# Another order for the opening stretch: modulation slabs fetched before the input, and filter spectra begun by parity

**Trace summary.** How to read it: one execution, slowest core, us unless ns; L and a number is a source line. 1 busy time by engine, 2 the same in 40 slices (tenths; PEclk the granted TensorE clock), 3 DMA queues, 4 the chain that set the end, 5 groups by cost and what they waited for, 6 DMA issues and landing times.

```text
span 1687.7 us, 18768 instructions
## 1 busy us (share of the span) xinstructions
PE 1637.9 (97%) x7182; PEld 1267.1 (75%) x7182; DVE 982.2 (58%) x1367; ACT 692.4 (41%) x1038; POOL 141.0 (8%) x150
## 2 busy tenths in 40 slices
PE   5999999999999999999999999999999999999997
PEld 1588764667788888888888787568877888888885
DVE  6985787664644324545888596665534453535352
ACT  4521465224443223335554578845434322212131
POOL 0221000152000000004000000222000100000001
PEclk9999999999999999999999999999999999999999
DMA  9544114322332243223232022335111222222221
GB/s 318 182 162 145 43 50 151 124 79 90 84 99 88 76 137 100 81 65 129 92 136 96 25 72 76 119 113 208 60 50 51 101 100 100 100 99 99 99 99 50
DMA packets 113560, 175.06 MB, mean 104 GB/s; under 512 B 3980, under 2 KB 56780, under 8 KB 112973
## 3 DMA queue, kind: packets, MB, share of 16 engines
q1 hardware_dynamic: 109724, 161.33, 28.0%
q0 software_dynamic: 3760, 12.72, 2.3%
HBM read 169.58 MB, written 4.46 MB: 103 GB/s over the span
## 4 chain that ended last, share of the span: by engine, by line
PE 83%; DVE 9%; ACT 3%; DMA 2%; issue 2%; SPq 1%; DVEq 0%; ACTq 0%
PE bank L888 16%; PE bank L890 16%; PE bank L889 16%; PE bank L925 6%; PE bank L926 6%; PE bank L930 5%; PE bank L1179 2%; PE bank L1194 2%; PE bank L1118 1%; PE bank L1130 1%; PE bank L1048 1%; PE bank L1324 1%; DMA weight_slots<-in_w_mod 1%; PE bank L1409 1%; PE bank L1384 1%
## 5 line engine op out<-in xcount | busy, mean ns | idle before, releaser
L3214 POOL TENSOR_TENSOR arena<-arena 128x512 f32<-128x512 f32 (+1 forms) x56 | 75.9, 1363 | 954.5 <-ACT arena L1626 951.2
L890 PE MATMUL bank<-hx_hi,weight_slots_lo 128*128 128x512 f32 x320 | 124.8, 390 | 0.0
L3169 DVE TENSOR_TENSOR weight_slots_lo<-weight_slots,weights_hi 128x2048 fp32r<-128x2048 f32 x30 | 67.4, 2289 | 93.8 <-ACT weights_hi L2307 93.8
L2307 ACT ACTIVATE weights_hi<-weight_slots 128x2048 fp32r<-128x2048 f32 x30 | 55.9, 1909 | 160.1 <-DMA weight_slots<-in_w_up 116.1
L1595 ACT ACTIVATE weights_hi<-weight_slots 128x2048 fp32r<-128x2048 f32 (+2 forms) x46 | 77.2, 1724 | 93.5 <-DMA weight_slots<-in_ffn_w_down 58.2
L889 PE MATMUL bank<-xn_lo,weights_hi 128*128 128x512 f32 x288 | 112.1, 389 | 0.0
L888 PE MATMUL bank<-sq_hi,weights_hi 128*128 128x512 f32 x256 | 99.6, 389 | 0.0
L889 PE MATMUL bank<-sq_lo,weights_hi 128*128 128x512 f32 x256 | 99.6, 389 | 0.0
L890 PE MATMUL bank<-sq_hi,weight_slots_lo 128*128 128x512 f32 x256 | 99.6, 389 | 0.0
L1581 ACT ACTIVATE arena<-bank 128x512 f32<-128x512 f32 (+2 forms) x107 | 53.2, 537 | 101.5 <-PE bank L890 46.5
L2348 DVE TENSOR_TENSOR weight_slots_lo<-weight_slots,weights_hi 128x2048 fp32r<-128x2048 f32 (+2 forms) x36 | 70.4, 1992 | 28.3 <-ACT weights_hi L1595 28.2
(11 more groups left out here) (443 smaller groups left out, 4071.0 us busy)
## 6 DMA issues: line engine op xcount, KB each, us to landing
weight_slots<-in_w_in SPq DMA_DIRECT2D x24, 1024.0 KB, 7.3
weight_slots<-in_ffn_w_up SPq DMA_DIRECT2D x22, 1024.0 KB, 6.4
weight_slots<-in_w_up SPq DMA_DIRECT2D x16, 1024.0 KB, 6.7
weight_slots<-in_w_down SPq DMA_DIRECT2D x16, 1024.0 KB, 6.2
weight_slots<-in_w_mod SPq DMA_DIRECT2D x14, 1024.0 KB, 9.5
arena<-in_w_mod POOLq DMA_DIRECT2D x32, 256.0 KB, 3.3
weight_slots<-in_w_out SPq DMA_DIRECT2D x8, 1024.0 KB, 7.5
weight_slots<-in_w_xkv SPq DMA_DIRECT2D x8, 1024.0 KB, 7.4
```

Source lines behind the costliest of these rows:

```text
L890: return mm(ps, ll, rh, start=False, stop=stop)
L2307: A(W_hi[:, s % 2, a:b], W[:, s % 2, a:b], ACT.Copy).then_inc(w_hi, 1)
L3169: V.tensor_tensor(W_lo[:, s % 2, a:b], W[:, s % 2, a:b], W_hi[:, s % 2, a:b].bitcast(F32), ALU.subtract).then_inc(w_lo, 1)
L3214: G.tensor_tensor(acc, acc, sq[i % 2][:, 0:width], ALU.add).then_inc(sq_added, 1)
```

**Starting point.**

| what | us |
|---|---|
| time, median of 3 runs (1689.96 to 1690.82) | 1690.09 |
| the profiled execution, its time and its span | 1689.88 and 1687.7 |
| TensorE busy in the span | 1637.9 (97%) |
| start of `h1`, of the first `h4`, of the first `k` product | 5.38, 20.32, 73.44 |
| TensorE busy in 0 to 10, 10 to 20, 20 to 30, 30 to 40 us | 1.12, 5.93, 7.33, 8.33 |
| TensorE's waits for the sine layers' activations, two in all | 7.6 |
| its wait for the transfer of a modulation slab | 3.2 |
| VectorE on the four filters of order 0 (`h4` banks), start to end | 22.21 to 34.43 |
| VectorE on those of order 1 | 36.39 to 48.75 |
| `x_parts` on TensorE | 4.16 |
| slab 0 on TensorE, and slabs 2 and 3 together | 1.93, 3.64 |

**Task.**

```python
mod_x = silu_c @ w_mod[l] + b_mod[l]          # the kernel's slabs 0 to 3 of w_mod give shift and scale
hx = modulate(rmsnorm(x, p["norm_mix"]), sh_a, sc_a)
hc = modulate(rmsnorm(ctx, p["norm_mix"]), csh_a, csc_a)
q_x, k_x, v_x, hy_x = jnp.split(hx @ p["w_in"], cuts, axis=-1)
...
# hyena_filters: three sine layers, one linear layer, a decay, and a transform
h = jnp.sin(freq * (z @ p["hy_w1"].astype(F32) + p["hy_b1"].astype(F32)))
h = jnp.sin(freq * (h @ p["hy_w2"].astype(F32) + p["hy_b2"].astype(F32)))
h = jnp.sin(freq * (h @ p["hy_w3"].astype(F32) + p["hy_b3"].astype(F32)))
h = h @ p["hy_w4"].astype(F32)
h = h * jnp.exp(-t * deltas)
...
return jnp.fft.rfft(k_full, axis=0)
```

**Change tried.** The transfers of slabs 0 and 1 come before the constants, `w4` and `delta`, slabs 2 and 3 before `dft_k`, and `x` comes after `dft_k`. TensorE multiplies slab 0 between `h1` and `h2`, and slab 1 between `h2` and `h3`; `mods_1` follows the eight `h4` of order 0. Spectra wait only for the filters of their own parity, and those of order 0 stand around the `h4` of order 1; the sums of squares of `x` come after them. ScalarE and VectorE follow that order. The products themselves are the same. `filter_heads` and `spectrum` hold loops that stood inline before.

```diff
@@ -129,16 +132,11 @@
 
     j = []
 
-    j += ["h1", "h2", "h3"]
+    j += ["h1", "h2", "mods_0", "h3"]
     pairs = [[f"h4_{o}_{t}_{d}" for d in range(2) for t in T_ORDER[2 * i:2 * i + 2]] for o in range(2) for i in range(2)]
-    j += ["x_parts"] + pairs[0] + pairs[1] + ["norm_x", "mods_0"] + pairs[2] + pairs[3]
-    for n, (o, c, m) in enumerate(SPECTRA):
-        j += [f"KE{c}_{o}_{m}"]
-        if n == 1:
-            j += ["mods_1"]
-        j += [f"KO{c}_{o}_{m}"]
-        if n == 1:
-            j += ["modc_0"]
+    ke, ko = ([[f"K{e}{c}_{o}_{m}" for c in ("re", "im") for m in range(2)] for o in range(2)] for e in "EO")
+    j += pairs[0] + pairs[1] + ["mods_1"] + ke[0][:2] + pairs[2] + pairs[3] + ke[0][2:] + ko[0]
+    j += ["x_parts", "modc_0", ke[1][0], "norm_x"] + ke[1][1:] + ko[1]
     j += ["norm_ctx"]
     j += [f"k_{m}" for m in range(HEADS)] + [f"kct_{t}" for t in range(2)]
     j += ["q_0"] + [f"kc_{n}" for n in range(2)] + ["q_1", "modc_4", "q_2", "q_3", "modc_5"]
...
@@ -656,9 +654,6 @@
                 load(hy_par[64 * e:64 * e + 64, :], hy_cols, "hy_par")
             load(w123[64:128, 0:192], io["hy_w123"], "w123")
             load(par[:], io["params"], "par")
-            load(xin, io["xT"].rearrange("(k p) t -> p k t", p=P), "x")
-            load(con[:], io["consts"], "con")
-            load(neg_taps[:], tables["neg_taps"], "neg_taps")
 
             def slot_free(s):
 
@@ -685,14 +680,17 @@
                     slot_free(s)
                 put(s, k8(s), rows(w, c0, 512))
 
+            slab("mod", 0, io["w_mod"], 0)
+            slab("mod", 1, io["w_mod"], 512)
+            load(con[:], io["consts"], "con")
+            load(neg_taps[:], tables["neg_taps"], "neg_taps")
             for e in range(2):
                 load(w4[64 * e:64 * e + 64, :], io["hy_w4"], "w4")
             load(delta, io["delta"].partition_broadcast(P), "delta")
-            slab("mod", 0, io["w_mod"], 0)
-            slab("mod", 1, io["w_mod"], 512)
-            load(Kdft, tables["dft_k"].rearrange("(t p) f -> p t f", p=P), "dft_k")
             slab("mod", 2, io["w_mod"], 1024)
             slab("mod", 3, io["w_mod"], 1536)
+            load(Kdft, tables["dft_k"].rearrange("(t p) f -> p t f", p=P), "dft_k")
+            load(xin, io["xT"].rearrange("(k p) t -> p k t", p=P), "x")
             load(lam_in, io["lam"].partition_broadcast(P).rearrange("p (a d) -> p a d", a=4), "lam")
             load(ctxT, io["ctxT"].rearrange("(k p) t -> p k t", p=P), "ctx")
             load(tiles(82, 2), io["rope"].rearrange("(a p) t -> p a t", p=P), "rope")
...
+            def modulation_slab(ps, s):
+
+                w = landed("mod", s)
+                if s == 0:
+                    pe.wait_ge(sem("silu_ready"), 1)
+                for k in range(KD):
+
+                    g = 32 * (k % 4)
+                    ins = mm(ps[g:g + 32, :], silu[:, k, 6 - 2 * s:38 - 2 * s], w[:, k, :], start=s % 2 == 0 and k < 4,
+                             stop=s % 2 == 1 and k >= KD - 4, tile_position=(0, g))
+                if s == 0:
+                    ins.then_inc(sem("mod_read"), 1)
+                return ins
@@ -1013,6 +1009,8 @@
                 ins = mm(ps[halves[e], 0:256], w123[0:33, 0:64], posT[0:33, :].rearrange("p (i e) -> p e i", e=2)[:, e, :],
                          start=True, stop=True, tile_position=(0, 64 * e))
             end(ins)
+            mods = open_bank("mods_0")
+            modulation_slab(mods, 0)
             for n in (1, 2):
                 pe.wait_ge(sem("sin_done"), n)
                 ps = begin(f"h{n + 1}")
@@ -1020,35 +1018,53 @@
                     ins = mm(ps[halves[e], 0:256], w123[halves[e], 64 * n:64 * n + 64], hT[n - 1][halves[e], 0:256],
                              start=True, stop=True, tile_position=(64 * e, 64 * e))
                 end(ins)
-            input_parts()
+                if n == 1:
+                    end(modulation_slab(mods, 1))
+
+            def filter_heads(o, i):
+
+                for d in range(2):
+                    for t in T_ORDER[2 * i:2 * i + 2]:
+                        ps = begin(f"h4_{o}_{t}_{d}")
+                        e = t // 2
+                        end(mm(ps[:], hT[2][halves[e], P * (t % 2):P * (t % 2) + P],
+                               w4[halves[e], 512 * (2 * o + d):512 * (2 * o + d) + 512], start=True, stop=True))
+
+            def spectrum(parity, o, c, m):
+
+                pe.wait_ge(sem("filter_ready"), NT * o + max(FILTER_ORDER[o].index(2 * parity + t) for t in range(2)) + 1)
+                src = (Psum_f if c == "re" else Diff_f)[o]
+                f0 = (256 if c == "im" else 0) + P * m
+                ps = begin(f"K{'EO'[parity]}{c}_{o}_{m}")
+                for t in range(2):
+                    ins = mm(ps[:], Kdft[:, 2 * parity + t, f0:f0 + P], src[:, 2 * parity + t, :], start=t == 0, stop=t == 1)
+                end(ins)
+
             pe.wait_ge(sem("sin_done"), 3)
             loaded(pe, "w4", 2)
-            for o in range(2):
-                for i in range(2):
-                    for d in range(2):
-                        for t in T_ORDER[2 * i:2 * i + 2]:
-                            ps = begin(f"h4_{o}_{t}_{d}")
-                            e = t // 2
-                            end(mm(ps[:], hT[2][halves[e], P * (t % 2):P * (t % 2) + P],
-                                   w4[halves[e], 512 * (2 * o + d):512 * (2 * o + d) + 512], start=True, stop=True))
-                if o == 0:
+            for i in range(2):
+                filter_heads(0, i)
+            ps = begin("mods_1")
+            for s in (2, 3):
+                ins = modulation_slab(ps, s)
+            end(ins)
+            loaded(pe, "dft_k")
+            for m in range(2):
+                spectrum(0, 0, "re", m)
+            for i in range(2):
+                filter_heads(1, i)
+            for m in range(2):
+                spectrum(0, 0, "im", m)
+            for o, c, m in SPECTRA[:4]:
+                spectrum(1, o, c, m)
+            input_parts()
+            all_modulation_columns()
+            for n, (o, c, m) in enumerate(SPECTRA[4:]):
+                spectrum(0, o, c, m)
+                if n == 0:
                     input_squares()
-                    modulation_pair(0)
-            loaded(pe, "dft_k")
-            for n, (o, c, m) in enumerate(SPECTRA):
-
-                pe.wait_ge(sem("filter_ready"), NT * (o + 1))
-                src = (Psum_f if c == "re" else Diff_f)[o]
-                f0 = (256 if c == "im" else 0) + P * m
-                for parity in range(2):
-                    if (n, parity) == (1, 1):
-                        modulation_pair(1)
-                    ps = begin(f"K{'EO'[parity]}{c}_{o}_{m}")
-                    for t in range(2):
-                        ins = mm(ps[:], Kdft[:, 2 * parity + t, f0:f0 + P], src[:, 2 * parity + t, :], start=t == 0, stop=t == 1)
-                    end(ins)
-                if n == 1:
-                    all_modulation_columns()
+            for o, c, m in SPECTRA[4:]:
+                spectrum(1, o, c, m)
 
             norm_sum("norm_ctx", CTX)
@@ -1663,8 +1679,7 @@
                 act.wait_ge(sem("sin_arg"), n + 1)
                 A(hT[n][:, 0:256], sin_u[:, 0:256], ACT.Sin).then_inc(sem("sin_done"), 1)
                 if n == 1:
-                    loaded(act, "x")
-                    input_square(range(KD))
+                    copy(mod_row[0], "mods_0", PS[jobs["mods_0"] % 8][:])
 
...
+            def decay(i):
+
+                o, n, d = i // 8, i // 2 % 4, i % 2
+                if i >= 2:
+                    evicted(act, f"h4_{(i - 2) // 8}_{FILTER_ORDER[(i - 2) // 8][(i - 2) // 2 % 4]}_{d}")
+                A(dec[d], delta[:, 512 * (2 * o + d):512 * (2 * o + d) + 512], ACT.Exp,
+                  scale=neg_taps[:, FILTER_ORDER[o][n]:FILTER_ORDER[o][n] + 1]).then_inc(sem("dec_ready"), 1)
+
+            for i in range(16):
+                decay(i)
+                if i == 9:
+                    for pair in SPECTRA[:2]:
+                        spectrum_out(*pair)
+                if i == 11:
+                    loaded(act, "x")
+                    input_square(range(2))
+                if i == 13:
+                    input_square(range(2, 4))
+            spectrum_out(*SPECTRA[2])
+            input_square(range(4, 6))
+            spectrum_out(*SPECTRA[3])
+            input_square(range(6, KD))
+            context_squares(range(3))
+            split_w("k", 0, (0,))
+            context_squares(range(3, 5))
+            full(act, "x_parts")
+            free(A(x_parts, PS[jobs["x_parts"] % 8][:], ACT.Copy, scale=1.0 / 32), "x_parts")
+            split_w("k", 0, (1,))
+            context_squares(range(5, 6))
+            norm_factor("norm_x")
+            context_squares(range(6, 7))
+            spectrum_out(*SPECTRA[4])
+            context_squares(range(7, KD))
             act.wait_ge(sem("lam_sum"), 1)
```

(47 more changed lines are left out.)

**Forecast.** Transfers at 387 GB/s, then TensorE, were taken to bound the opening: dft_k near 39.8 us plus 37 us of work put k near 77.2 us, 3.8 us later. Forecast 1693.9 us, between 1690.4 and 1696.8.

**After the run.** About level: a run takes 0.15% more time than it did.

The changed kernel takes 1692.51 us (median of 20 runs, 1690.89 to 1695.69) against 1690.13 us for the kernel before (20 runs): a ratio of 1.0015, 95% interval 1.0009 to 1.0021, or 2.4 us slower by the medians. The profiled execution took 1691.23 us with a span of 1689.4 us (before 1689.88 and 1687.7).

What follows compares the result with a forecast made beforehand.

Steps and rivals of the forecast that it cites:

- the mechanism of slower: Opening stretch: slab 3 and dft_k land later, TensorE stays busy behind them, so the k product starts 3.8 us later.
- The likeliest case named: Whole kernel: slower, chance 0.55, against 0.33 for within 0.2% and 0.12 for faster.
- When slab 3 lands: Opening transfers: 2.1 MB more ahead, 5.4 us at 387 GB/s, puts slab 3 near 37.1 us and dft_k near 39.8.
- The work behind: TensorE from dft_k's landing to k: spectra 27.8 us, order 1's h4 4.2, x_parts 1.9, columns and norms; 37 us.
- The sine chain: Sine layers ahead of the h4: a delay of about 5 us, hidden under the slabs' transfer.
- k starts near 77.2 us, 3.8 us later than before: First k product on TensorE: start after dft_k's landing and the work behind; whatever moves it moves the end.
- The clock: TensorE after the new gaps: a lower granted clock could add 1 us.

**Why the prediction was right, and where it was too large.**

The direction, and the mechanism of slower, were right: forecast were 1693.9 us with a range of 1690.4 to 1696.8, measured 1692.51. The likeliest case named, slower by over 0.2%, was not met: the ratio is 1.0015, or 0.15%.

**The main cause.** The kernel is slower because TensorE's long run of work ahead of the first `k` product (the first of the big matrix products, behind which TensorE stays busy) now starts when slab 3 of the modulation weights and the table `dft_k` have landed, and both land later than what it waited for before. In the profile slab 3's product starts at 36.67 us after a wait of 3.00 us, and the filter spectra at 39.38 us, 0.1 us after `dft_k`; before, slab 1 ended the last long wait at 31.67 us. These 5.0 us became 3.05 at the `k` product (76.49 against 73.44 us), because 1.0 us less work stands behind the wait and a wait of 0.96 us for VectorE in front of the `k` product is gone. With nothing but the transfers altered, the halves of `w4` and `delta` (weights and decay of the filters) that only the second filter order reads, 1.05 MB, moved behind `dft_k`, the `k` product went from 76.49 to 73.08 us and the ratio to the kernel before from 1.0015 to 0.9992. With slabs 2 and 3 left out of the transfers it was 73.41 us and 0.9989.

**When slab 3 lands.** Predicted from 2.1 MB more ahead of it at 387 GB/s: 37.1 us, and 39.8 us for `dft_k`. Measured 36.67 and 39.3. The sum treats the transfers as one line that is served in order of issue, and the profile agrees. The Trainium skill, "DMA: Bandwidth & Descriptors", section "Queues, rings and completion order", says that on each of the DMA engines descriptors are consumed in ring order, but also that completion is not FIFO per issuing engine; here the table, issued behind slab 3, was indeed the last thing that TensorE waited for. The rate is not as steady as the prediction took it: while `w4` moves it is near 200 GB/s. That did no harm, because `w4` stands ahead of slab 1 before and ahead of slab 3 after, and so drops out of the difference.

**The work behind.** Predicted 37 us from the start of the spectra to the `k` product; measured 76.49 - 39.38 = 37.1 us. That it fits so well is in part luck, since four errors nearly cancel. Counted from start to start, the first eight spectrum records took 4.5 us instead of 3.5, on the lower clock, and the next 24 took 10.85 instead of 10.4; the `h4` of order 1 took 3.6 us instead of 4.2, and the modulation columns and the two norms 2.4 us together instead of 3. `x_parts` took 1.92 us, as forecast (4.16 before, with 2.7 us of waits for ScalarE).

**The sine chain.** The prediction called the delay that slab 0, multiplied first, brings to the sine layers, about 5 us (first `h4` at 25.38 us, before 20.32), hidden under the transfers. With slabs 0 and 1 multiplied one place later, the second sine layer's product was back at 10.32 us (16.04 in the changed kernel) and the first `h4` 1.9 us earlier, yet the `k` product moved by only 0.14 us, to 76.35, and the ratio stayed at 1.0013. So 1.9 of the 5 us are shown to be hidden; the other 3.2 us were not taken out by themselves, because the `h4` then waited for `w4`.

**What was mis-sized.** The step "k starts near 77.2 us, 3.8 us later than before", and so the end by as much. The start was 76.49 us, 3.05 us later. Of this miss of 0.7 us, 0.4 is in the adding: `dft_k` at 39.8 us and 37 us of work give 76.8, and the prediction doesn't say where its other 0.4 us come from. The rest is the start of the spectra, at 39.38 us and not 39.8. Between the `k` product and the end, the difference shrinks further. In the two profiled executions the kernel after is 3.2 us behind at 302 us, 2.5 us at 311 us (in this execution of the kernel before, 16 short transposes took 3.60 us against 2.58) and 1.7 us at the end of the span; the medians differ by 2.4 us. With runs of one kernel that differ by some 4 us (1688.47 to 1692.35), the 0.7 us between 3.05 and 2.4 can't be assigned.

**The clock.** Named as a possible 1 us. It cost about 0.9 us in the first eight spectrum records (4.57 us at a granted clock of 0.50 up to 41 us, against 3.67 at full clock in the kernel with the halves moved), and slab 1's product had lost 1.15 us before (3.08 against the 1.93 us of slab 0), so the change neither gains nor loses much by it. Slab 3's product also lost 0.7 us (2.63 against 1.92), but it ended at 39.3 us, just when `dft_k` landed, so that cost nothing by itself. The largest loss, 6.44 us against 4.02 for the first `h4`, lies ahead of the wait for slab 3 and costs nothing either. The Trainium skill, "TensorE: Matmul & The Clock Gate", section "What's actually happening", puts it so: "the default state is throttled, and activity releases the throttle." The rows agree: from 25 to 31 us, right after TensorE had waited 3.78 us for a sine layer, the granted clock was 0.51, in effect the lower of the two levels (1.2 of 2.4 GHz). One row does not fit: from 12.5 to 16 us the column reads 1.00, yet slab 0's product took 3.64 us there, against 1.93 in the kernel before. Why is open; it lies ahead of the wait too.

**What to carry to other kernels.**

When transfers run full from the start, put them in the order in which the busiest engine needs them, and count the bytes ahead of the last one it waits for: that sum gave the landing of slab 3 to 0.4 us. Data that is read only later need not be in that line: moving 1.05 MB back brought the `k` product 3.4 us forward. That undid the loss and no more: the kernel with it took 1688.13 us, a ratio of 0.9992 (0.9983 to 1.0002) to the kernel before, so a gain over it is not shown. Filling an early wait with other products pays only if the wait that then comes last is earlier too.

**What the runs showed of the hardware that was not expected.**

An idle stretch costs again in the work behind it. With slabs 2 and 3 multiplied only behind the second order's `h4`, TensorE idled 3.72 us, the granted clock of 31 to 39 us was 0.61, and the first eight spectrum records took 6.21 us. With the halves of `w4` and `delta` moved, the idle time before the same records was 0.39 us, and they took 3.67 us.

The two `w4` transfers, each to 64 of 128 partitions, did not move at full rate: in the changed kernel the windows while `w4` was in flight (about 19 to 23 us) show 197 to 262 GB/s:

```profile
18.00:19.00 1.00, 0.99 (x12) 1.00 0.94 197
19.00:20.00 1.00, 0.93 (x12) 1.00 0.94 205
20.00:21.00 1.00, 0.06 (x2) 1.00 1.13 262
21.00:22.00 1.00, 0.59 (x4) 1.00 0.94 197
...
23.00:24.00 1.00, 0.00 (x0) 1.00 0.94 393
```

The columns are us, PE busy, granted clock, DMA share and GB/s. With half of `w4` put off, the rate was back at 354 GB/s in 20 to 21 us, and the dip came again with the half put off: 240 and 225 GB/s from 35 to 37 us. That the 64 partitions are the reason was not tried.
